# Forgetting heads' scores in two matmuls (128 and 69 rows) in place of three (64, 64 and 69)

**Trace summary.** One profiled execution on the slowest core, in us unless ns is written; L12 is line 12 of the kernel. 1 busy time (PEld: TensorE's weight loads), 2 busy tenths in 40 slices (PEclk: granted clock), 3 DMA queues, 4 the chain that ended last, 5 costly groups with the idle time before them and its releaser, 6 DMA issues. The chain is left out here.

```text
span 1231.2 us, 14152 instructions; the slowest of 8 cores (1201.0 to 1231.2 us)
## 1 busy us (share of the span) xinstructions
PE 1019.7 (83%) x5018; PEld 830.7 (67%) x5018; DVE 649.6 (53%) x1383; ACT 454.4 (37%) x803; POOL 287.5 (23%) x276
## 2 busy tenths in 40 slices
PE   3979865996799779877981299999999989889798
PEld 3867644785687557666770167777777878778677
DVE  3788627533333334234543233755373787987384
ACT  4466436322232223223331224242424256346441
POOL 2104713000000001001000252453233365542000
PEclk9989886998899889988995555575656688889799
DMA  6746756499889989997999842443344457552671
GB/s 213 253 151 211 220 209 196 113 122 112 141 175 102 99 163 134 116 116 137 129 92 133 201 121 73 92 101 83 92 110 110 111 127 156 160 127 54 244 282 38
DMA packets 150438, 172.98 MB, mean 140 GB/s; under 512 B 74248, under 2 KB 120720, under 8 KB 145440
## 3 DMA queue, kind: packets, MB, share of 16 engines
q1 hardware_dynamic: 146224, 157.22, 64.5%
q0 software_dynamic: 4144, 14.86, 4.1%
HBM read 116.67 MB, written 55.38 MB: 140 GB/s over the span
## 5 line engine op out<-in xcount | busy, mean ns | idle before, releaser
L1644 ACT ACTIVATE at_probs<-at_st 128x512 f32<-128x512 f32 (+1 forms) x96 | 50.6, 527 | 239.0 <-PE at_st L1514 127.4
L1740 DVE TENSOR_REDUCE at_chunk_max<-at_s 128x1 f32<-128x512 f32 x96 | 65.0, 690 | 128.3 <-PE at_s L1480 68.4
L824 POOL TENSOR_TENSOR ke_x_rest<-key_xT,ke_x_lead 128x1024 fp32r<-128x1024 f32 x16 | 38.5, 2404 | 385.8 <-ACT ke_x_lead L925 385.8
L1030 DVE TENSOR_SCALAR ke_stat<-ke_stat 128x1 f32<-128x1 f32 x16 | 2.4, 152 | 217.2 <-ACT ke_junk L930 217.2
L113 PE MATMUL ow_blk<-ow_w_rest,ow_x_lead 128*128 128x512 f32 (+1 forms) x176 | 73.1, 416 | 33.3 <-DVE ow_w_rest L508 33.3
L1510 PE MATMUL at_st<-at_q_rest,at_k_lead 64*128 64x128 f32 (+7 forms) x256 | 97.1, 379 | 1.5 <-DVEq L1754 1.5
L1512 PE MATMUL at_st<-at_q_lead,at_k_lead 69*128 69x128 f32 (+7 forms) x256 | 96.2, 376 | 0.0
L1480 PE MATMUL at_s<-at_k_lead,at_q_lead 69*128 69x512 f32 (+1 forms) x96 | 50.3, 575 | 42.9 <-DMA at_q_rest<-scratch_q_rest 35.6
L1529 PE MATMUL at_o<-at_p_lead,at_v_rest 128*66 128x256 f32 (+3 forms) x256 | 83.1, 333 | 3.0 <-DVE at_p_rest L1760 1.8
L1511 PE MATMUL at_st<-at_q_lead,at_k_rest 64*128 64x128 f32 (+7 forms) x256 | 85.2, 333 | 0.0
L1760 DVE TENSOR_TENSOR at_p_rest<-at_probs,at_p_lead 128x512 fp32r<-128x512 f32 (+1 forms) x96 | 75.5, 787 | 6.5 <-ACT at_p_lead L1645 5.1
(11 more groups left out here) (402 smaller groups left out, 2821.7 us busy)
## 6 DMA issues: line engine op xcount, KB each, us to landing
ow_w_raw<-in_w_own SPq DMA_DIRECT2D x40, 512.0 KB, 5.7
me_w_raw<-in_w_mix SPq DMA_DIRECT2D x10, 1024.0 KB
key_xT<-in_xT SPq DMA_DIRECT2D x16, 512.0 KB, 7.6
ke_x_tok<-in_x SPq DMA_DIRECT2D x16, 512.0 KB
key_w<-in_w_key SPq DMA_DIRECT2D x24, 256.0 KB, 3.9
scratch_fv_lead<-ke_fv_lead SPq DMA_DIRECT2D x16, 264.0 KB, 11.4
scratch_fv_rest<-ke_fv_rest SPq DMA_DIRECT2D x16, 264.0 KB, 15.1
scratch_mv_lead<-ke_mv_lead SPq DMA_DIRECT2D x16, 264.0 KB, 6.0
```

The costliest lines, as they stand in the source:

```text
L1740: v.tensor_reduce(chunk_max[r, i % 2, t, w:w + 1], s_ps[use % 2][r, :], AX.X, ALU.max).then_inc(s_out, 1)
```

**Old kernel.**

| | us |
|---|---|
| median of 3 runs | 1266.9 |
| lowest and highest | 1265.08, 1279.57 |
| profiled execution: span of the slowest core (core 0) | 1231.2 |
| spans of the eight cores | 1201.0 to 1231.2 |
| TensorE busy, core 0 | 1019.7 (83%) |
| VectorE busy | 649.6 (53%) |
| ScalarE busy | 454.4 (37%) |
| GpSimd busy | 287.5 (23%) |

**Reference program.**

```
def fox_branch(fq, fk, fv, ff, b_f, q_norm, k_norm):
    q = rmsnorm(fq.reshape(B, S, 8, 64), q_norm)
    k = rmsnorm(fk.reshape(B, S, 8, 64), k_norm)
    cum = jnp.cumsum(log_sigmoid(ff + b_f), axis=1)
...
    logits = einsum('bqhd,bkhd->bhqk', q, k) * scale + (c_q - c_k)
    p = softmax(where(allowed, logits, -inf)); out = einsum('bhqk,bkhd->bqhd', p, v)
```

**Modification.** For forgetting heads the rest product of the queries gets the five extra rows, and the two products with `q_lead` are put into one matmul: keys' lead on partitions 0 to 63 and keys' rest on 64 to 127 (both in `k_rest`, one DMA), against the query lead twice over (`q_two`).

```
-                        nc.tensor.matmul(out, kl[0:r, ks], qr[0:r, qs], start=True, stop=False)
-                        nc.tensor.matmul(out, kr[0:r, ks], ql[0:r, qs], start=False, stop=False)
-                        ins = nc.tensor.matmul(out, kl[0:f, ks], ql[0:f, qs], start=False, stop=not diagonal)
+                        if x:
+
+                            nc.tensor.matmul(out, kr[:, ks], q2[:, qs], start=True, stop=False)
+                            ins = nc.tensor.matmul(out, kl[0:f, ks], qr[0:f, qs], start=False, stop=not diagonal)
+                        else:
+                            nc.tensor.matmul(out, kl[0:r, ks], qr[0:r, qs], start=True, stop=False)
+                            nc.tensor.matmul(out, kr[0:r, ks], ql[0:r, qs], start=False, stop=False)
+                            ins = nc.tensor.matmul(out, kl[0:f, ks], ql[0:f, qs], start=False, stop=True)
```

```
-                    for out, name in zip(fk_out, ("fk_lead", "fk_rest")):
-                        sp.dma_start(a[name].rearrange("(j e) d t -> (e d) j t", e=2)[:, :, tok], out[:, :, :].bitcast(F32)).then_inc(f_stored, 16)
+                    for part, out in enumerate(fk_out):
+                        for e in range(2):
+                            sp.dma_start(a["fk"].rearrange("(j e) n d t -> e n d j t", e=2)[e, part, :, :, tok], out[e * HD:(e + 1) * HD, :, :].bitcast(F32)).then_inc(f_stored, 16)
```

```
-                            todo.append((q_lead[b][r, :].rearrange("o (j s) -> o j s", s=CHUNK), own_sums))
-                        todo += [(k_rest[b][0:HD, :], a["fk_rest"][h]), (q_rest[b][0:HD, :], a["q_rest"][0:HD, H + h, :])]
+                            for dst in (q_lead, q_rest):
+                                todo.append((dst[b][r, :].rearrange("o (j s) -> o j s", s=CHUNK), own_sums))
+                        todo += [(k_rest[b][:, :], a["fk"][h].rearrange("n d t -> (n d) t")), (q_rest[b][0:HD + 3, :], a["q_rest"][0:HD + 3, H + h, :]),
+                                 (q_two[b][:, :], a["q_two"][:, h, :])]
```

```
-                    v.tensor_copy(q_lead[i % KB][r, :], s_ps[use % 2][r, 0:OWN]).then_inc(s_out, 1)
+                    v.tensor_copy((q_lead, q_rest)[x][i % KB][r, :], s_ps[use % 2][r, 0:OWN]).then_inc(s_out, 1)
```

```
-        key_rows = m.sb("key_rows", [P, S])
+        key_rows = probs[:, :, :].rearrange("p r c -> p (r c)")
+                act.wait_ge(mask_set, KB)
```

More of the change, by code:

```diff
@@ L324, in store_queries @@
                     pool.dma_start(a["q_rest"][0:rows[x], hs, :], q_rest[0:rows[x], hs, :].bitcast(F32)).then_inc(q_stored, 16)
+                    if x:
+                        pool.dma_start(a["q_rest"][HD:HD + 3, hs, :], q_lead[HD:HD + 3, hs, :].bitcast(F32)).then_inc(q_stored, 16)
+                        for half in range(2):
+                            pool.dma_start(a["q_two"][half * HD:(half + 1) * HD, :, :], q_lead[0:HD, hs, :].bitcast(F32)).then_inc(q_stored, 16)
                 for n in range(2 * (NBLK - FIRST_GATE)):
@@ L934, in turned_leads @@
                 def turned_leads(t, part):
-                    turned, ps, gain_, out, lead, stored, blocks = part
+                    turned, ps, gain_, out, lead, stored, step, blocks = part
                     act.wait_ge(turned, t + 1)
-                    act.wait_ge(stored, 32 * t)
+                    act.wait_ge(stored, step * t)
                     nc.scalar.activation(out[0][:, :, :], ps[:, 0:blocks, :], ACT.Copy, scale=gain_[:, 0:1]).then_inc(lead, 1)
-                fox = (f_turned, f_ps, gain_f, fk_out, f_lead, f_stored, 4)
-                nope = (n_turned, n_ps, gain_n, mn_out, n_lead, n_stored, 4)
-                pe_ = (p_turned, f_ps, gain_p, mp_out, p_lead, p_stored, 2)
+                fox = (f_turned, f_ps, gain_f, fk_out, f_lead, f_stored, 64, 4)
+                nope = (n_turned, n_ps, gain_n, mn_out, n_lead, n_stored, 32, 4)
+                pe_ = (p_turned, f_ps, gain_p, mp_out, p_lead, p_stored, 32, 2)
                 lead_of_x(0)
@@ L1101, in rest_of @@
                 def rest_of(t, part):
[L1102 removed]
+                    lead, ps, gain_, out, split, stored, step, blocks = part
                     dve.wait_ge(lead, t + 1)
[L1104 removed]
+                    dve.wait_ge(stored, step * t)
                     v.scalar_tensor_tensor(out=out[1][:, :, :], in0=ps[:, 0:blocks, :], scalar=gain_[:, 0:1],
                                            in1=out[0][:, :, :].bitcast(F32), op0=ALU.mult, op1=ALU.subtract).then_inc(split, 1)
[L1108 to L1110 removed]
+                fox = (f_lead, f_ps, gain_f, fk_out, f_split, f_stored, 64, 4)
+                nope = (n_lead, n_ps, gain_n, mn_out, n_split, n_stored, 32, 4)
+                pe_ = (p_lead, f_ps, gain_p, mp_out, p_split, p_stored, 32, 2)
                 valid3 = valid[:, :].unsqueeze(2).to_broadcast([P, NT, H])
@@ L1222, in attend @@
     heads = [(1, h) for h in range(H)] + [(0, h) for h in range(H)]
-    loads = [8 if x else 6 for x, h in heads]
+    loads = [11 if x else 6 for x, h in heads]
     arrived = [16 * sum(loads[i % KB:i + 1:KB]) for i in range(NH)]
@@ L1246, in attend @@
         k_lead, k_rest = ([m.sb(f"k_{n}{b}", [P, S], F32R) for b in range(KB)] for n in ("lead", "rest"))
-        q_lead, q_rest = ([m.sb(f"q_{n}{b}", [P, OWN], F32R) for b in range(KB)] for n in ("lead", "rest"))
+        q_lead, q_rest, q_two = ([m.sb(f"q_{n}{b}", [P, OWN], F32R) for b in range(KB)] for n in ("lead", "rest", "two"))
         v_lead, v_rest = ([m.sb(f"v_{n}{b}", [P, NT, VH], F32R) for b in range(2)] for n in ("lead", "rest"))
-        key_rows = m.sb("key_rows", [P, S])
         probs = m.sb("probs", [P, RING, CH])
+        key_rows = probs[:, :, :].rearrange("p r c -> p (r c)")
         p_lead, p_rest = (m.sb(f"p_{n}", [P, RING, CH], F32R) for n in ("lead", "rest"))
@@ L1498, in score @@
                     width = OWN - j0 * CHUNK
-                    kl, kr, ql, qr = (t[i % KB] for t in (k_lead, k_rest, q_lead, q_rest))
+                    kl, kr, ql, qr, q2 = (t[i % KB] for t in (k_lead, k_rest, q_lead, q_rest, q_two))
                     qs = slice(j0 * CHUNK, OWN)
@@ L2094, in build @@
     scratch = {"silu": (OT, P, 3 * WIDTH), "mix": (OT, P, 3 * D), "u": (NT, P, WIDTH), "par": (P, PAR), "toep": (STEP, GC, STEP * GB * GC)}
-    split = {"q_lead": (P, 2 * H, OWN), "q_rest": (P, 2 * H, OWN), "cum": (4, NT, H, P)}
+    split = {"q_lead": (P, 2 * H, OWN), "q_rest": (P, 2 * H, OWN), "cum": (4, NT, H, P), "fk": (H, 2, HD, S), "q_two": (P, H, OWN)}
     for part in ("lead", "rest"):
-        split |= {f"fk_{part}": (H, HD, S), f"mn_{part}": (H, NOPE, S), f"mp_{part}": (H, ROPE, S),
+        split |= {f"mn_{part}": (H, NOPE, S), f"mp_{part}": (H, ROPE, S),
                   f"fv_{part}": (H, P, NT, VH), f"mv_{part}": (H, P, NT, VH)}
```

12 lines of the change are left out of this document (4 added, 8 removed).

**Outcome.** Change in run time: -4.4%.

The changed kernel takes 1214.8 us (median of 4 runs, 1212.5 to 1226.6), the kernel before, beside it on the same chip, 1273.2 (median of 4, 1265.1 to 1288.7). The ratio is 0.956 [0.947, 0.964]: 58 us less. In some executions the cores of one die show a lower clock and the whole takes a few per cent longer; the times given are medians of all runs, while the ratios compare only the executions without that, so a ratio can differ from the quotient of its two times.

What follows compares the result with a forecast made beforehand. It took TensorE to bound the forgetting heads. Core 4, becoming slowest, saves 51 us there and pays 5 for loads and stores, so the slowest span goes from 1231.2 to 1169; with 35.7 around it, 1205 us, range 1182 to 1230.

Steps and rivals of the forecast that it cites:

- The pair's price: Forgetting heads: each of a key tile's two remaining score matmuls takes 0.21 us at 1.2 GHz, 0.12 at 2.4 GHz.
- none is 64 high: Forgetting heads' score matmuls, then 128 and 69 rows, load weights ahead; 0.64 us less per tile, 10.3 us per head.
- Forgetting stretch: Eight forgetting heads on core 0 go from 266.2 to 190 us: 179 plus load waits of 7.6 and 3.5.
- as equal: Per forgetting head, 16 fewer score matmuls (1.9 to 3.4 us) and 8 more mask matmuls (0 to 1.7 us) cancel.
- after head 2: Sign against the prediction: a window waiting for `k_rest`, `q_two` or `q_rest` later than head 2; no size given.
- The rival with a clock that stays low: Forgetting heads stay at 1.2 GHz: stretch 210 us, 20 more than forecast, 1225 us in all; chance 0.10.
- the one whose weights aren't loaded ahead: Forgetting heads' pair still takes 0.51 us per matmul, saving 27 us at best: 1245 us in all; chance 0.05.
- Loads ahead of the first window: At attention's start, head 0's set grows by 0.65 MB with the queue full: 4 us more.
- the rival of 10 to 15 us more: Front loads stall the queue more in heads 0 to 2, before head 2 runs: 1215 to 1220 us; chance 0.13.
- Stores and rows: Key stage's stores 1 us (up to 8), queries' stores nothing (up to 6), `key_rows` copies nothing (up to 3).
- The attention's start: Sign against the prediction: attention starting over 8 us later than 693.5 on core 0, putting the cost into stores or first loads.
- with the 35.7 us around the span: Last step of the sum: median 1266.9 less slowest span 1231.2, added to the forecast span 1169 to give 1205.

Runs made afterwards that it cites:

- e12: Kernel before with all three score matmuls of a forgetting head 64 rows high, five rows left out, output not the layer's: 1184.3 us, ratio 0.972.
- e3: Kernel before with all three score matmuls of a forgetting head 69 rows high, the added rows zero, no stacking: 1169.5 us, ratio 0.952.
- ctl: Kernel before, unchanged, profiled anew: 1229.5 us, ratio 1.000.
- e1: Kernel before with only its stores of forgetting keys cut into halves of 64 partitions: 1237.5 us, ratio 1.008.
- e9: e3 with split waits: lead loads first on their own semaphore, the row of maxima waiting for the rest: 1166.0 us, ratio 0.947.
- a0: The changed kernel, no edit, run again on another chip against the kernel before: 1172.7 us, ratio 0.952.
- after: The changed kernel as profiled in the first comparison with the kernel before: 1214.8 us, ratio 0.956.
- e10: The changed kernel with split waits: lead loads first on their own semaphore, the row of maxima waiting for the rest: 1167.2 us, ratio 0.959.
- e2: The changed kernel with whole 128-partition key stores, scratch laid out part first, `k_rest` loaded in two DMAs: 1166.8 us, ratio 0.951.
- e5: The changed kernel with scratch laid out part first as in e2, but stored in halves: 1177.1 us, ratio 0.954.
- e8: e2 with split waits: lead loads first on their own semaphore, the row of maxima waiting for the rest: 1164.5 us, ratio 0.948.

**Why the prediction was right, and where it was not.**

**What bounds.** TensorE bounded the forgetting heads, and its pauses were the cause. In one reading the prediction was a slice off: TensorE reads 9 from the 24th slice to the 32nd, the 33rd reads 8, and the clock of the 27th reads 7; nothing hangs on it. The price of a change of height comes out of two independent differences and of the timeline. A forgetting head of the kernel before has 32 of them (two for each key tile), one of e12 has 12 (two for each block), one of e3 none. The stretches of eight heads are 250.0 us with 32 (mean of before, ctl, e1), 212.9 with 12 and 197.8 with none (e3, e9). They differ by 37.1 us for the first 160 changes, 0.23 each, and by 15.1 for the other 96, 0.16 each (together 52.2 for 256, 0.20 each), give or take 5 us in each difference. These also hold what the higher clock gives back: 0.67 in ctl, 0.72 in e12, 0.76 in e3, as means of the cores. In the timeline a change is (1.23 - 0.64)/2 = 0.29 us at 1.2 GHz and 256 queries, (0.91 - 0.64)/2 = 0.14 at 64 queries, (0.57 - 0.36)/2 = 0.10 at 2.4 GHz. That is shown.
The Trainium skill, TensorEngine Tiling (Array Packing), Key Properties, states that changing the tiling mode drains TensorE, and its list of Available Configurations has modes of 64 and of 128 rows; the pauses of e12, at the ends of blocks alone, agree with it.
The Trainium skill, TensorE: Matmul & The Clock Gate, Part 3, states that a load overlaps a running matmul only where the row group differs; the trace speaks against it, with L1520's load at 841.47 inside L1519's matmul of 841.44, both from row 0 up.

**The pair's price**, 0.21 and 0.12 us: 0.21 to 0.22 and 0.12 to 0.14. Right.

**The reason given for the gain** was "none is 64 high". Right, and e3 shows it is nearly the whole reason: the matmul saved for each tile, to which the title of the change points, adds little. From the end of the key stage's tail to the end of the forgetting heads, first window and row of maxima included, a0 takes 31.5 + 6.6 + 185.0 = 223.1 us and e3 26.0 + 6.6 + 197.1 = 229.7. With its relatives, the change takes 222.2, 223.1 and 223.3 us (after, a0, e10), those with three of 69 rows 229.7 and 230.1 (e3, e9), and the stacked versions that load `k_rest` in two DMAs 230.5 to 233.1. So stacking brings 7 us where it comes with the single load, and nothing where it doesn't. 128 matmuls at 0.12 to 0.21 us would be 15 to 27. They aren't worth that; in a0, as a mean of the cores, TensorE is busy for 148 of 185 us and VectorE for 141, so neither bounds alone. And about 5 us are paid back for `q_two` and the larger `k_rest` ahead of the first window.

**Forgetting stretch**, 190 us forecast, 185.8 measured. Its terms were both off. Eight heads without their load waits were put at 22.4 us each, the latent heads' figure; they take (185.8 - 18.2)/8 = 20.9. Two things are in the 1.5 us between. The latent heads of this execution take 148.8/7 = 21.3 on core 0, at a clock of 0.92 in place of 0.86; and 16 score matmuls fewer and 8 masks more were taken "as equal", which leaves the other 0.4. In the mean of the cores the shares are the other way about: latent heads 21.8, forgetting heads without their load waits 20.9, so 0.9 us of each head come from "as equal". The load waits were put at 7.6 + 3.5 = 11.1 us; the waits above show 18.2, of which head 1's is 13.3. The other two, 1.1 and 3.8 us, are for later heads; the last comes at 815.18, ahead of head 3's first window, and such a wait the prediction had named as a sign against it ("after head 2"). The steady loads run closer to their due time than forecast. The errors of 12 and 7 us nearly cancel; that 190 came so near 185.8 is in part luck.

**The clock** above 0.75: 0.78 on core 0, 0.79 as the mean of the cores, and on one footing 0.67 (ctl) to 0.78 (a0). Core 0 of a0 stands at 0.73, though, under the 0.75 that was forecast for all cores. The rival with a clock that stays low is refuted, and so is the one whose weights aren't loaded ahead, by the loads at 841.47 and the empty "<-issue". VectorE's share is 142.3/185.8 = 0.77, a bit above the 0.7 forecast, the DMA share 0.66 against 0.7, and 32.1 MB moved where 31.8 were worked out.

**Loads ahead of the first window**, 4 us: 26.1 to 31.5, 5.4 us. Head 1's wait, where 3.5 us more were forecast, goes from 7.6 to 13.3 on core 0 of the profile after; in the mean of the cores it goes from 8.3 (ctl) to 11.5 (a0), 3 us. Right in kind, and small by 1 to 2 us; the rival of 10 to 15 us more did not come about. But bytes alone don't set these waits, as the prediction had it: two loads with the bytes of one cost 8 us more (e2, e5, e8).

**Stores and rows.** Nothing for GpSimd's stores: the own stage is 176 to 179 us in all kernels. 1 us for the key stage's stores: e1 has 4, which the scatter hides. Nothing for `key_rows`: the first window to the row of maxima takes 6.6 us in both kernels.

**The attention's start.** The prediction gave more than 8 us of delay as the sign of costly stores or first loads. It was 62.8 us in the profile after, and by that sign the prediction would have been wrong. Most of it isn't the change's: a0 has the same code and starts at 709.66 on core 0, 16 us late, and at 699.1 in the mean of the cores, against 693.1 (before) and 689.7 (ctl). That is 6 to 9 us, 5.4 of them the loads; the rest lies within the scatter of the stages ahead. The sign did not allow for two profiles taken in unlike executions, nor for the scatter of one core.

**The sum and its footing.** A step failed that the result hides: "with the 35.7 us around the span". The profiled execution of the changed kernel took 1212.7 us with a longest span of 1210.9; in every run for which both are known, 1.7 to 1.9 us lie around the span. So the profile of before, at a span of 1231.2, came from an execution of some 1233 us, like those on the three chips of the experiments, and not from one of the 1265 to 1280 that I set it against. I took a difference of executions for launch time. Since it was added on both sides it left the difference of 62 us untouched (58 measured, and 59 for a0, whose ratio is 0.952), and the level came out near, by luck, because those slower executions were what the first comparison met again. Where the ~40 us sit is known, in the key stage (508.0 against 468.5, tail 31.0 against 22.7); why the transfers there run slower, at 118 GB/s with the queues full, stays open.

**Which core ends last.** I forecast core 4; it was core 0. The spread of the forgetting stretch did shrink, from 240.6-266.9 to 178.1-185.8 us, but the spans still differ by 26 us (30 before), now mostly by the key stage, which takes 500.5 to 519.5 us.

**What to carry to other kernels.**

Before counting matmuls, look at their contraction heights: where 64 rows and more than 64 alternate, each change costs 0.1 to 0.3 us here, and padding the low ones with a few zero rows (e3) removes it at no cost that showed. Stacking two products along the contraction does the same and saves a matmul, but doubles the keys' rest that is loaded; here it brought 7 us at most, and none where the stacked keys came in two DMAs of 64 partitions in place of one of 128. And set a profile's span against the time of its own execution, never against the median of others.

The best ratios are those of e8 and e9 (0.948 and 0.947), but the intervals of all versions without changes of height overlap, so none is shown to beat the change. e3 is the smallest edit among them.

**What the runs showed of the hardware.**

- Matmuls of 69 rows follow each other without a pause (e3), and so do 128 and 69 (the change), 96 and 98 (latent heads) and 64 and 64 (e12). Between 64 rows and 69 there is one, 0.29 us at 1.2 GHz and 256 columns, 0.14 at 1.2 GHz and 64 columns, 0.10 at 2.4 GHz and 64 columns; between 64 and the mask's 128 rows there is one too (e12).
- At 1.2 GHz a score matmul starts 0.21 us after the one before it, be it 64 columns wide (the change, e3), 128 (latent heads) or 256 (e12). All of them load 128 columns of weights; that the loads set this pace would fit, but no run here shows it.
- 1 MB of keys in one load of 128 partitions in place of two loads of 64, and in the order of scratch that goes with it, is worth 7 to 10 us by the end of the forgetting heads (223 against 231 to 233).
- The same program took 1273 us in the first comparison and 1232 on each of three chips; the two profiles of the changed kernel put that difference into the stage whose DMA share is near 1.
